# Whole filler chunks in steps of their own, a unit's turns in two steps, two banks for the last fillers, and residual loads spread over the late product

## The chip, the cores and the metric

The kernel runs on one core of one Trainium2 chip. The metric is the device time of one execution in microseconds (us), taken as the median of three runs. In the rows PE is the matrix engine TensorE (PEld its weight loads), DVE is VectorE, ACT is ScalarE, POOL is GpSimd, and SP is SyncE, which here issues most loads.

## The reference

One step of a decoder layer with two parallel branches, for a prompt of 16 learned and 1024 given rows and for 8 samples of one new row with 1024 past keys each. Cut to what matters here:

```python
def merge_residual(h, o_pool, o_attn, z_attn, w_out):
    return h + jnp.concatenate([o_pool, o_attn * jax.nn.silu(z_attn)], axis=-1) @ w_out
...
    idx, valid = indexer_select(qi, wi, ki, q_pos, n_sel)     # top 256 keys of each query
    s = jnp.einsum('btgrd,btkgd->btgrk', q, k_sel) * HEAD_DIM ** -0.5
    s = s - slopes * dist            # ALiBi; not selected or not visible: -inf
    p = jax.nn.softmax(s, axis=-1)
    o = jnp.einsum('btgrk,btkgd->btgrd', p, v_sel)
...
y_prompt = rmsnorm(merge_residual(hp, o_pool, o_attn, z_attn, w_out), final_norm_g)[:, 16:]
```

There are 8 query heads of 128 in two groups (4 heads to one key and value head), the model width is 2048, and w_out has 2048 rows: the first 1024 meet the pool branch, the last 1024 the attention branch.

## The kernel before

Everything up to 1277.89 us of the profiled run (input projections, indexer and top-k) is the same in both kernels. Then come four stages, in which each engine runs its own loop over one order of work that plain Python lists give at build time.

*Prompt attention.* Queries lie in nine tiles, from tile 8 (16 rows) and tile 7 (all 1024 keys in sight) down to tile 0 (128 keys). A *unit* v is one tile with one group of four heads; there are 18. Step k, from 0 to 78, works on head k % 4 of unit k // 4. `score(k)` is the product of queries and keys on TensorE (three passes that split each float into a high and a low part). `soft(k)` is what the others do: VectorE adds the distance term and takes the maximum (L1570, the *add*), ScalarE takes the exp (L1222), and two steps later the result is divided by its sum, on VectorE in even steps (L1537) and on ScalarE in odd ones (L1230). Six steps after a unit began, its probabilities are turned block by block of 128 keys: a *turn* is four transpositions (L1896) into bank 6 or 7 of the accumulator memory, ScalarE copies them out (L1208, `pts`), and a *weigh* multiplies them with the values into bank 2 (L1910). When a unit is done, VectorE's `gate` (L1548) multiplies bank 2 with the gate of the branch; it stands at the end of `soft` in step 4v+10 for unit v. The first weigh of a unit waits for the gate of the unit before. In the same steps, when k % 8 is 6, VectorE first makes `ql` (L1505), the low half of the next tile's queries.

*Fillers.* The product of the pool branch with the first half of w_out doesn't depend on the attention and is put between its steps. A *triple* is three matmuls (L695) for one of 8 slices of the contraction; eight triples make a *chunk* of 24 matmuls that accumulates in bank 3: 384, 384 and 280 columns for each of 16 output blocks. ScalarE copies a finished chunk to `stage` (L659); the next chunk waits for that. After the third chunk of a block, ScalarE and VectorE split the weights of the block after next (L626 and `out_lo`, L631), and the result goes to memory as a *part*. 216 triples run in the prompt stage, 96 in the sample stage (1613.60 to 1756.44 us), 72 as *last fillers* (1756.44 to 1800.48 us).

*Late product.* For 48 parts j the attention's half of w_out is multiplied (L2024), `join` adds the part (L1633), the sum is transposed (L2012, `turn_h`) and `add_residual` adds x (L1645). Its weights are split by ScalarE and VectorE (L641, L646). SyncE loads the parts (`load_part`, L961), three tiles of x for each of three chunks (`load_x`, L967), weights (L619) and the final norm's factors (L985), all in one order.

Of the kernel before, what the change touches and what calls it, by code (L numbers as in the profile page):

```python
# [17 lines left out]
ACT = mybir.ActivationFunctionType  # L18
# [4 lines left out]
META, SEQ, NSAMP = 16, 1024, 8  # L23
# [5 lines left out]
HEADS, KVH, HD = 8, 2, 128  # L29
# [10 lines left out]
HALF = KT // 2  # L40
NMAIN = C_QI // 128
NQI = IH * ID // 128
NOUT = D // 128
# [24 lines left out]
def keys_of(i):  # L68

    return min(128 * (i + 1), L)  # L70
# [33 lines left out]
def build(nc, io):  # L104
# [20 lines left out]
    with ExitStack() as top:  # L125
# [117 lines left out]
        S = {}  # L243
# [282 lines left out]
        def back_blocks(k):  # L526

            if k < LAG:
                return []
            v, r = divmod(k - LAG, 4)  # L530
            if v >= len(AUNITS) or r == 3:
                return []
            i = AUNITS[v][0]
            return [(v, j) for j in range(r * (i + 1) // 3, (r + 1) * (i + 1) // 3)]

        def gated_at(k):

# [1 line left out]
            return v if r == 0 and 0 <= v < len(AUNITS) else None  # L539

        LAST_K = NHEAD + LAG + 1
        FILLS = [("fill", n, c, k) for n in range(NOUT) for c in range(len(OUT_CHUNKS)) for k in range(HALF)]
        IN_PROMPT, IN_SAMPLES = 216, 96

        def prompt_order():

            fills = FILLS[:IN_PROMPT]
            first = 8
            cost = [0 if k < first else 350 + (keys_of(AUNITS[k // 4][0]) if k < NHEAD else 100) for k in range(LAST_K)]
            order, waiting, done, t = [], None, 0, 0  # L550
            for k in range(LAST_K):
                order.append(("score", k))
                if waiting:
                    order.append(waiting)
                    waiting = None
                if k < HALF:
                    order.append(("operand", k))
                until = len(fills) * sum(cost[:k + 1]) // sum(cost)
                blocks = back_blocks(k)
                here, share = fills[done:until], max(1, len(blocks))  # L560
                done = until
                for x in range(share):
                    if x < len(blocks):
                        order.append(("turn", *blocks[x], t))
                    if x == 0:
                        order.append(("soft", k))
                    order += here[x * len(here) // share:(x + 1) * len(here) // share]
                    if x < len(blocks):
                        if waiting:
                            order.append(waiting)  # L570
                        waiting = ("weigh", *blocks[x], t)
                        t += 1
            assert not waiting
            return order

        def sample_order():

            fills = FILLS[IN_PROMPT:IN_PROMPT + IN_SAMPLES]
            order, done = [], 0
            for count, what in ([(3, ("keys", m)) for m in range(NSAMP * KVH + 1)] + [(17, ("probs", 0)), (4, ("copied", 0))]  # L580
                                + [(3, ("values", b)) for b in range(NSAMP)]):
                order += fills[done:done + count] + [what]
                done += count
            return order + fills[done:]

        def last_order():

            fills = FILLS[IN_PROMPT + IN_SAMPLES:]
            order = []
            for k in range(HALF):  # L590
                order += [("operand", k)] + fills[k * len(fills) // HALF:(k + 1) * len(fills) // HALF]
            return order

        def loaded_blocks(p):

# [53 lines left out]
        def fill_act(act, n, c, k):  # L649

            if k < HALF - 1:
                return
            t0, tn = OUT_CHUNKS[c]
            act.wait_ge(S["o_mm"], 3 * n + c + 1)
            if c == 0 and n < 2:
                act.wait_ge(S["op_lo"], HALF)
            if c == 0 and n >= 2:
                act.wait_ge(S[f"stored{n % 2}"], 16 * (stored_blocks(n % 2) + n // 2))
            nc.scalar.activation(stage[:, n % 2, t0:t0 + tn], ps[:, 3, 0:tn], ACT.Copy).then_inc(S["o_kept"], 1)  # L659
# [24 lines left out]
        def fill_pe(pe, n, c, k):  # L684

            t0, tn = OUT_CHUNKS[c]
            if c == 0 and k == 0:
                pe.wait_ge(S["ow_lo"], n + 1)
            if n == 0 and c == 0:
                pe.wait_ge(S["op_lo"], k + 1)  # L690
                pe.wait_ge(S["abias"], 8)
            elif k == 0:
                pe.wait_ge(S["o_kept"], 3 * n + c)
            for w, x in ((whi, 0), (whi, 1), (wlo, 0)):
                last = nc.tensor.matmul(ps[:, 3, 0:tn], w[:, n % 2, k, :], opart[:, k, x, t0:t0 + tn],  # L695
                                        start=k == 0 and w is whi and x == 0, stop=k == HALF - 1 and w is wlo)
            if k == HALF - 1:
                last.then_inc(S["o_mm"], 1)
# [16 lines left out]
        def tiles_of(c):  # L715

            return [t for t in range(3 * c, 3 * c + 3)]
# [19 lines left out]
        def _(sp):  # L737
# [225 lines left out]
            def load_x(c):  # L963

                for t in tiles_of(c):
                    for r0, n, src in x_parts(t):
                        sp.dma_start(fh[r0:r0 + n, c % 2, t - 3 * c, :], src).then_inc(S[f"x_in{c}"], 16)  # L967

            late_weights(sp, 2)
            late_weights(sp, 3)  # L970
# [1 line left out]
            for p in range(2):  # L972
                sp.wait_ge(S[f"stored{p}"], 16 * (stored_blocks(p) + NOUT // 2))
            load_part(0)
            load_part(1)
            load_x(0)
            load_part(2)
            load_part(3)
            for j in range(PARTS):
                if j + 4 < PARTS:  # L980
                    late_weights(sp, j + 4)
                    load_part(j + 4)
                if j == 1:
# [1152 lines left out]
```

## Time and profile before

| | us |
|---|---|
| median of 3 runs (2031.62 to 2031.99) | 2031.95 |
| the profiled execution | 2034.64 |
| its span, from the first to the last instruction | 2032.9 |
| TensorE busy | 1887.0 (93%) |
| VectorE busy | 1003.9 (49%) |
| ScalarE busy | 595.2 (29%) |

The mean granted clock of TensorE is 0.974 of full speed. TensorE's share is high nearly everywhere, so the table alone doesn't say where time is lost; for that the stretches have to be read one at a time. Times within the run are given from the start of the span.

### The profile page before, as it was taken

What the parts mean: (1) busy time and instruction counts of PE and PEld (TensorE: products, weight loads), DVE (VectorE), ACT (ScalarE), POOL (GpSimd) and SP (SyncE); (2) the same over time, 40 slices, a digit from 0 to 9 for tenths busy, and PEclk for the clock granted to TensorE, in tenths of its full rate; (3) what the DMA queues carried; (4) which work ended last, traced back from release to release, by engine and by line L of the source; (5) the groups of instructions that cost most, each with busy time, mean ns of one, the idle gap of its engine ahead of it and who ended that gap; (6) DMA issues with size and microseconds to landing.
All of it is one profiled execution on the core that took longest, in us unless ns stands there. A gap on an engine that the chain in (4) does not pass through costs nothing.

```text
span 2032.9 us, 27737 instructions
## 1 busy us (share of the span) xinstructions
PE 1887.0 (93%) x11014; PEld 1711.4 (84%) x11014; DVE 1003.9 (49%) x1641; ACT 595.2 (29%) x885; POOL 220.6 (11%) x227
## 2 busy tenths in 40 slices
PE   5999989989999999999999999699998999888996
PEld 4999977868999999999999999377776766588996
DVE  6400148854666665656565655633334401134656
ACT  6211136741111111111111111544544421222333
POOL 5200000003000000223232410000000031000000
PEclk8999989999999999999999999789999999998998
DMA  6222143213322223232313231512222472366685
GB/s 227 54 85 73 42 94 84 55 44 85 93 81 66 66 69 106 69 125 68 131 62 131 63 127 48 167 43 84 84 73 84 131 244 74 123 229 189 198 234 189
DMA packets 255617, 218.13 MB, mean 107 GB/s; under 512 B 25496, under 2 KB 235664, under 8 KB 252143
## 3 DMA queue, kind: packets, MB, share of 16 engines
q1 hardware_dynamic: 236985, 152.37, 26.5%
q10 hardware_dynamic: 13230, 50.72, 6.6%
q0 software_dynamic: 5312, 13.83, 2.1%
q8 instruction: 59, 0.97, 0.2%
q14 instruction: 31, 0.25, 0.0%
HBM read 164.79 MB, written 52.54 MB: 107 GB/s over the span
## 4 chain that ended last, share of the span: by engine, by line
PE 81%; DVE 6%; ACT 4%; DMA 4%; issue 3%; SPq 2%; POOL 0%; DVEq 0%; ACTq 0%; POOLq 0%
PE ps L350 49%; PE ps L695 9%; PE ps L2024 7%; PE ps L1910 3%; PE ps L1882 3%; PE ps L1770 2%; PE ps L1896 2%; PE ps L1953 1%; DVE score L1415 1%; PE ps L1979 1%; PE ps L1841 1%; ACT stage L659 1%; DMA wraw<-w_out 1%; PE ps L1942 1%; ACT wraw L1063 1%
## 5 line engine op out<-in xcount | busy, mean ns | idle before, releaser
L350 PE MATMUL ps<-ahi,whi 128*128 128x350 f32 (+1 forms) x2112 | 463.8, 326 | 5.1 <-DVE wlo L328 2.7
L350 PE MATMUL ps<-alo,whi 128*128 128x350 f32 (+1 forms) x2112 | 461.5, 324 | 0.0
L350 PE MATMUL ps<-ahi,wlo 128*128 128x350 f32 (+1 forms) x2112 | 460.2, 324 | 0.0
L350 PEld LDWEIGHTS ps<-ahi,whi 128*128 128x128 f32 x2112 | 361.3, 190 | 8.6 <-ACT stage L507 3.0
L350 PEld LDWEIGHTS ps<-alo,whi 128*128 128x128 f32 x2112 | 362.3, 190 | 0.0
L350 PEld LDWEIGHTS ps<-ahi,wlo 128*128 128x128 f32 x2112 | 361.8, 190 | 0.0
L328 DVE TENSOR_TENSOR wlo<-wraw,whi 128x1024 fp32r<-128x1024 f32 x88 | 119.4, 1358 | 448.8 <-ACT whi L319 448.6
L695 PE MATMUL ps<-opart,whi 128*128 128x384 f32 (+1 forms) x768 | 205.0, 352 | 36.1 <-ACT stage L659 36.1
L319 ACT ACTIVATE whi<-wraw 128x1024 fp32r<-128x1024 f32 x88 | 93.3, 1061 | 379.1 <-PE ps L350 358.2
L1443 DVE MATCH_REPLACE8 score<-m,score 128x640 f32<-128x640 f32 (+6 forms) x224 | 204.3, 924 | 0.0
L1433 DVE MAX8 m<-score 128x8 f32<-128x640 f32 (+6 forms) x224 | 191.8, 926 | 16.1 <-POOL score L2058 15.8
L2024 PE MATMUL ps<-oattn,whi 128*128 128x384 f32 (+1 forms) x768 | 187.1, 330 | 7.8 <-DVE wlo L646 7.8
L695 PEld LDWEIGHTS ps<-opart,whi 128*128 128x128 f32 x768 | 128.3, 191 | 56.9 <-ACT stage L659 34.8
L505 ACT ACTIVATE stage<-ps 128x700 f32<-128x700 f32 (+1 forms) x45 | 34.0, 755 | 442.6 <-PE ps L350 442.5
L2024 PEld LDWEIGHTS ps<-oattn,whi 128*128 128x128 f32 x768 | 132.5, 190 | 8.7 <-DVE wlo L646 8.5
L1570 DVE CUSTOM_DVE_ANT_0 prob<-score,ps 16x1040 f32<-16x1040 f32 (+6 forms) x56 | 52.3, 934 | 152.5 <-PE ps L1896 92.2
L695 PE MATMUL ps<-opart,wlo 128*128 128x384 f32 (+1 forms) x384 | 124.8, 325 | 0.0
L2024 PE MATMUL ps<-oattn,wlo 128*128 128x384 f32 (+1 forms) x384 | 124.2, 323 | 0.0
L641 ACT ACTIVATE whi<-wraw 128x1024 fp32r<-128x1024 f32 x48 | 50.9, 1061 | 144.1 <-PE ps L2024 119.6
L1910 PE MATMUL ps<-pts,vtok 128*128 128x512 f32 (+1 forms) x180 | 83.1, 545 | 6.6 <-DVE osb L1548 2.6
L631 DVE TENSOR_TENSOR wlo<-wraw,whi 128x1024 fp32r<-128x1024 f32 x16 | 19.5, 1224 | 136.7 <-ACT whi L626 136.7
L1208 ACT ACTIVATE pts<-ps 128x512 f32<-128x512 f32 (+2 forms) x90 | 46.6, 518 | 128.4 <-PE ps L1896 128.3
(204 smaller groups left out, 2106.1 us busy)
## 6 DMA issues: line engine op xcount, KB each, us to landing
wraw<-w_in SPq DMA_DIRECT2D x88, 512.0 KB, 3.8
wraw<-w_out SPq DMA_DIRECT2D x64, 512.0 KB, 5.3
proj_scratch<-stage ACTq DMA_DIRECT2D x44, 524.0 KB, 2.7
part_scratch<-stage ACTq DMA_DIRECT2D x16, 524.0 KB, 2.8
xt<-x_prompt SPq DMA_DIRECT2D x7, 1024.0 KB, 5.8
fh<-x_prompt SPq DMA_DIRECT2D x7, 1024.0 KB, 10.0
y_prompt<-fh ACTq DMA_DIRECT2D x7, 1024.0 KB, 6.9
qraw<-proj_scratch SPq DMA_DIRECT2D x24, 256.0 KB, 4.4
```

Source lines behind the costliest of these rows:

```text
L319: nc.scalar.activation(hi[:, s, :, 0:width], wraw[:, 2 * p + s, :, 0:width], ACT.Copy).then_inc(S["w_hi"], 1)
L328: nc.vector.tensor_tensor(lo[:, s, :, 0:width], wraw[:, 2 * p + s, :, 0:width], hi[:, s, :, 0:width].bitcast(F32), ALU.subtract).then_inc( ...
L350: last = nc.tensor.matmul(ps[0:width, 3 * pair(n) + c, 0:tn], w[:, s, k, 0:width], m[:, a, t0:t0 + tn], start=(a == 0 and w is hi and m is ...
L641: nc.scalar.activation(whi[:, j % 2, :, :], wraw[:, j % 4, :, :], ACT.Copy).then_inc(S["lw_hi"], 1)
L695: last = nc.tensor.matmul(ps[:, 3, 0:tn], w[:, n % 2, k, :], opart[:, k, x, t0:t0 + tn], start=k == 0 and w is whi and x == 0, stop=k == H ...
L1208: nc.scalar.activation(pts[0:kn, t % 2, 0:w], ps[0:kn, 6 + t % 2, 0:w], ACT.Copy).then_inc(S["pt_copied"], 1)
L1433: x = nc.vector.max(m8[0:r, m, :], score_of(t)[0:r, :])
L1443: x = nc.vector.match_replace(score_of(t)[0:r, :], m8[0:r, m, :], score_of(t)[0:r, :], NEG_TAKEN)
L1570: nc.vector.tensor_tensor_reduce(x, dist_of(i)[0:n, :], psf[0:n, o:o + w], 1.0, NEG_TAKEN, ALU.add, ALU.max, peak).then_inc(S["abias"], 1)
L1882: last = nc.tensor.matmul(psf[0:n, o + c:o + c + cw], q[:, (u // KVH) % 2, 4 * g + r, 0:n], m[:, g, c:c + cw], start=m is akh and q is qh, ...
L1910: nc.tensor.matmul(ps[:, 2, 0:4 * n], vtok[0:kn, j, 128 * g:128 * g + 128], pts[0:kn, t % 2, 0:4 * n], start=j == 0, stop=j == i).then_inc ...
L2024: last = nc.tensor.matmul(ps[:, j % 3, 0:tn], w[:, j % 2, k, :], oattn[:, k, x, t0:t0 + tn], start=k == 0 and w is whi and x == 0, stop=k ...
```

## The change

*Prompt.* A unit's turns lie in two steps (4v+6 and 4v+7) where they lay in three. Fillers run as whole chunks and only in steps without turns (4v+8 and 4v+9); some of these get none. *Samples.* Whole chunks stand before every third key step, three before the probabilities, one before the copy and two among the values. *Last fillers.* The chunks use banks 3 and 7 in turn, and a chunk waits for the copy of the one before the last. *Late product.* SyncE issues the three tiles of x for the first chunk before part 1, where they stood after it, and the tiles of the other chunks one at a time.

```diff
             v, r = divmod(k - LAG, 4)
-            if v >= len(AUNITS) or r == 3:
+            if v >= len(AUNITS) or r >= 2:
                 return []
             i = AUNITS[v][0]
-            return [(v, j) for j in range(r * (i + 1) // 3, (r + 1) * (i + 1) // 3)]
+            return [(v, j) for j in range(r * (i + 1) // 2, (r + 1) * (i + 1) // 2)]
...
-        FILLS = [("fill", n, c, k) for n in range(NOUT) for c in range(len(OUT_CHUNKS)) for k in range(HALF)]
-        IN_PROMPT, IN_SAMPLES = 216, 96
+        FILLS = [[("fill", n, c, k) for k in range(HALF)] for n in range(NOUT) for c in range(len(OUT_CHUNKS))]
+        IN_PROMPT, IN_SAMPLES = 27, 12
...
-            fills = FILLS[:IN_PROMPT]
-            first = 8
-            cost = [0 if k < first else 350 + (keys_of(AUNITS[k // 4][0]) if k < NHEAD else 100) for k in range(LAST_K)]
+            free = [k for k in range(HALF + 1, LAST_K) if not back_blocks(k)]
+            cost = [350 + (keys_of(AUNITS[k // 4][0]) if k < NHEAD else 100) for k in free]
...
-                for x in range(share):
-                    if x < len(blocks):
-                        order.append(("turn", *blocks[x], t))
+                if not blocks:
+                    order.append(("soft", k))
+                for x, block in enumerate(blocks):
+                    order.append(("turn", *block, t))
                     if x == 0:
                         order.append(("soft", k))
-                    order += here[x * len(here) // share:(x + 1) * len(here) // share]
-                    if x < len(blocks):
-                        if waiting:
-                            order.append(waiting)
-                        waiting = ("weigh", *blocks[x], t)
-                        t += 1
+                    if waiting:
+                        order.append(waiting)
+                    waiting = ("weigh", *block, t)
+                    t += 1
+                if k in free:
+                    until = IN_PROMPT * sum(cost[:free.index(k) + 1]) // sum(cost)
+                    for chunk in FILLS[done:until]:
+                        order += chunk
+                    done = until
...
+            before = ([("keys", m) for m in (1, 4, 7, 10, 13, 16)] + [("probs", 0)] * 3 + [("copied", 0)]
+                      + [("values", b) for b in (3, 6)])
...
+        def fill_bank(q):
+
+            return 7 if q >= IN_PROMPT + IN_SAMPLES and q % 2 else 3
...
             elif k == 0:
-                pe.wait_ge(S["o_kept"], 3 * n + c)
+                q = 3 * n + c
+                pe.wait_ge(S["o_kept"], q - (q > IN_PROMPT + IN_SAMPLES))
...
             load_part(0)
+            for t in range(3):
+                load_x(0, t)
             load_part(1)
-            load_x(0)
             load_part(2)
             load_part(3)
...
-                if j == 1:
-                    load_x(1)
+                if j in (5, 7, 9):
+                    load_x(1, (j - 5) // 2)
+                if j == 11:
                     sp.dma_start(fg[:, :], fin_g.partition_broadcast(128)).then_inc(S["fg_in"], 16)
                 if j == NOUT + 10:
                     sp.wait_ge(S["y_out0"], 16 * 3)
-                    load_x(2)
+                if NOUT + 10 <= j < NOUT + 13:
+                    load_x(2, j - NOUT - 10)
```

TensorE's order in step 22, the first turn step of unit 4 (tile 6, 896 keys), from behind the score on. Before, with what each row waits for in brackets:

```order
L1896 MATMUL ps<-cst,prob 128x128 [waits pt_copied,normed1,normed0]
L1896 MATMUL ps<-cst,prob 128x128 x3
L695 MATMUL ps<-opart,whi 128x384 x2
L695 MATMUL ps<-opart,wlo 128x384
L695 MATMUL ps<-opart,whi 128x280 [waits o_kept]
L695 MATMUL ps<-opart,whi 128x280
L695 MATMUL ps<-opart,wlo 128x280
L1896 MATMUL ps<-cst,prob 128x128 [waits pt_copied]
L1896 MATMUL ps<-cst,prob 128x128 x3
L695 MATMUL ps<-opart,whi 128x280 x2
L695 MATMUL ps<-opart,wlo 128x280
```

Two more triples of 280 columns follow there, and then the unit's first weigh, which waits for `gated` and `pt_copied`. In the changed kernel the same step from behind the score to the next score reads (the lines have moved by 11):

```order
L1907 MATMUL ps<-cst,prob 128x128 [waits pt_copied,normed1,normed0]
L1907 MATMUL ps<-cst,prob 128x128 x3
L1907 MATMUL ps<-cst,prob 128x128 [waits pt_copied]
L1907 MATMUL ps<-cst,prob 128x128 x3
L1921 MATMUL ps<-pts,vtok 128x512 [waits gated,pt_copied]
L1907 MATMUL ps<-cst,prob 128x128 [waits pt_copied]
L1907 MATMUL ps<-cst,prob 128x128 x3
L1921 MATMUL ps<-pts,vtok 128x512 [waits pt_copied]
L1893 MATMUL ps<-akh,qh 128x512 [waits abias]
```

The fillers between the turns are gone, a third turn has come into the step, and the first weigh stands directly behind two turns.

SyncE's order at the start of the late product, where `part` is the stored filler result, `fh` takes x, `wraw` the weights and `fg` the final norm's factors. Before:

```order
L961 DMA part<-part_scratch 128x384 x2
L967 DMA fh<-meta_tokens 16x2048
L967 DMA fh<-x_prompt 112x2048
L967 DMA fh<-x_prompt 128x2048 x2
L961 DMA part<-part_scratch 128x384 x2
L619 DMA wraw<-w_out 128x8x128
L961 DMA part<-part_scratch 128x384
L619 DMA wraw<-w_out 128x8x128
L961 DMA part<-part_scratch 128x384
L967 DMA fh<-x_prompt 128x2048 x3
L985 DMA fg<-final_norm_g 128x2048
L619 DMA wraw<-w_out 128x8x128
```

And in the changed kernel, to the third weight block:

```order
L970 DMA part<-part_scratch 128x384
L975 DMA fh<-meta_tokens 16x2048
L975 DMA fh<-x_prompt 112x2048
L975 DMA fh<-x_prompt 128x2048 x2
L970 DMA part<-part_scratch 128x384 x3
L626 DMA wraw<-w_out 128x8x128
L970 DMA part<-part_scratch 128x384
L626 DMA wraw<-w_out 128x8x128
L970 DMA part<-part_scratch 128x384
L626 DMA wraw<-w_out 128x8x128
```

Part 1 has moved behind the three tiles of x, and the second three tiles with `fg` have left the place between the second and the third block of weights.

## Rows read from the trace of the kernel before

**Rows 1.** The page's first part: busy us, share of the span, instructions.

```profile
PE 1887.0 (93%) x11014; PEld 1711.4 (84%) x11014; DVE 1003.9 (49%) x1641; ACT 595.2 (29%) x885; POOL 220.6 (11%) x227
```

**Rows 2.** Windows by stage: length; busy us by engine; PEclk, DMA share, GB/s.

```profile
1330.15:1613.60 283.45, 258.95 (x1384) 206.58 (x1383) 104.13 (x317) 136.99 (x279) 4.35 (x8) 0.99 0.27 78
...
1756.44:1800.48 44.04, 36.69 (x218) 34.37 (x217) 12.68 (x13) 13.38 (x18) 0.00 (x0) 1.00 0.58 183
```

**Rows 3.** TensorE's waits, the four stages in turn: us in total, times, longest.

```profile
PE ps L695 <- ACT stage L659: 21.3, 18, 2.2
...
PE ps L695 <- ACT stage L659: 6.9, 10, 1.7
...
PE ps L695 <- ACT stage L659: 7.4, 8, 3.3
...
PE ps L2024 <- DVE wlo L646: 7.8, 2, 6.5
PE ps L2012 <- DVE stage L1633: 2.4, 1, 2.4
```

**Rows 4.** Timeline of steps 22 and 23: start, us, what [idle before].

```profile
1410.21 0.57 PE L1882 MATMUL ps<-akh,qh 128*128 128x512 f32 x2
...
1411.43 0.60 PE L1896 MATMUL ps<-cst,prob 128*128 128x128 f32 x4
1411.63 1.09 DVE L1570 CUSTOM_DVE_ANT_0 prob<-score,ps 128x896 f32<-128x896 f32 x1 [2.82 <-PE ps L1882]
...
1411.79 0.59 PE L695 MATMUL ps<-opart,whi 128*128 128x384 f32 x2
...
1413.62 1.22 DVE L1505 TENSOR_TENSOR ql<-qin,qh 128x1024 fp32r<-128x1024 f32 x1
...
1414.76 0.68 DVE L1548 TENSOR_TENSOR osb<-ps,zbuf 128x512 f32<-128x512 f32 x1
...
1415.43 0.42 PE L695 MATMUL ps<-opart,whi 128*128 128x280 f32 x2
...
1415.81 0.42 PE L695 MATMUL ps<-opart,whi 128*128 128x280 f32 x2
...
1418.28 1.02 PE L1910 MATMUL ps<-pts,vtok 128*128 128x512 f32 x2
...
1419.14 0.60 PE L1896 MATMUL ps<-cst,prob 128*128 128x128 f32 x4
...
1419.77 0.60 ACT L1208 ACTIVATE pts<-ps 128x512 f32<-128x512 f32 x1 [3.93 <-PE ps L1896]
...
1422.22 0.58 ACT L1208 ACTIVATE pts<-ps 128x512 f32<-128x512 f32 x1
```

**Rows 5.** VectorE by form, 1357.6 to 1616: busy us, mean ns | idle before.

```profile
L631 DVE TENSOR_TENSOR wlo<-wraw,whi 128x1024 fp32r<-128x1024 f32 x8 | 9.8, 1224 | 11.5 <-ACT whi L626 11.5
...
L1570 DVE CUSTOM_DVE_ANT_0 prob<-dist,ps 128x256 f32<-128x256 f32 x8 | 3.4, 420 | 14.0 <-PE ps L1896 8.0 <-PE ps L1882 6.0
```

**Rows 6.** TensorE's timeline after one wait, and the window behind it.

```profile
1354.88 0.59 PE L695 MATMUL ps<-opart,whi 128*128 128x384 f32 x2 [2.20 <-ACT stage L659]
...
1356.40:1359.80 3.40, 3.40 (x11) 2.92 (x10) 0.54 (x1) 0.00 (x0) 0.00 (x0) 0.50 0.15 59
```

**Rows 7.** TensorE's timeline between two chunks of the last fillers.

```profile
1782.01 0.51 PE L695 MATMUL ps<-opart,whi 128*128 128x384 f32 x2
1782.36 0.34 PE L695 MATMUL ps<-opart,wlo 128*128 128x384 f32 x1
1783.28 0.53 PE L695 MATMUL ps<-opart,whi 128*128 128x280 f32 x2 [0.58 <-ACT stage L659]
```

**Rows 8.** Timeline at the start of the late product.

```profile
1811.54 0.49 PE L2012 MATMUL ps<-cst,stage 128*128 128x128 f32 x3
...
1817.52 0.56 DVE L1645 TENSOR_TENSOR fh<-ps,fh 128x384 f32<-128x384 f32 x1 [5.50 <-DMA fh<-x_prompt]
```

**Rows 9.** VectorE's waits, 1330.15 to 1613.60: us in total, times, longest.

```profile
DVE prob L1570 <- PE ps L1896: 93.8, 15, 11.9
```

More of the change, by code:

```diff
@@ L557, in prompt_order @@
                     order.append(("operand", k))
-                until = len(fills) * sum(cost[:k + 1]) // sum(cost)
                 blocks = back_blocks(k)
-                here, share = fills[done:until], max(1, len(blocks))
-                done = until
-                for x in range(share):
-                    if x < len(blocks):
-                        order.append(("turn", *blocks[x], t))
+                if not blocks:
+                    order.append(("soft", k))
+                for x, block in enumerate(blocks):
+                    order.append(("turn", *block, t))
@@ L565, in prompt_order @@
                     if x == 0:
                         order.append(("soft", k))
-                    order += here[x * len(here) // share:(x + 1) * len(here) // share]
-                    if x < len(blocks):
-                        if waiting:
-                            order.append(waiting)
-                        waiting = ("weigh", *blocks[x], t)
-                        t += 1
-            assert not waiting
+                    if waiting:
+                        order.append(waiting)
@@ L574, in prompt_order @@
+                    waiting = ("weigh", *block, t)
[5 more added lines that the diff above has]
+                    done = until
+            assert not waiting and done == IN_PROMPT
             return order
         def sample_order():
-            fills = FILLS[IN_PROMPT:IN_PROMPT + IN_SAMPLES]
-            order, done = [], 0
@@ L580, in sample_order @@
[L580 to L584, printed above, removed]
+            before = ([("keys", m) for m in (1, 4, 7, 10, 13, 16)] + [("probs", 0)] * 3 + [("copied", 0)]
+                      + [("values", b) for b in (3, 6)])
@@ L586, in last_order @@
+            order, done = [], IN_PROMPT
+            for what in ([("keys", m) for m in range(NSAMP * KVH + 1)] + [("probs", 0), ("copied", 0)]
+                         + [("values", b) for b in range(NSAMP)]):
+                for _ in range(before.count(what)):
+                    order += FILLS[done]
+                    done += 1
+                order.append(what)
+            assert done == IN_PROMPT + IN_SAMPLES
+            return order
         def last_order():
-            fills = FILLS[IN_PROMPT + IN_SAMPLES:]
@@ L589, in last_order @@
             order = []
-            for k in range(HALF):
-                order += [("operand", k)] + fills[k * len(fills) // HALF:(k + 1) * len(fills) // HALF]
-            return order
+            for k, chunk in enumerate(FILLS[IN_PROMPT + IN_SAMPLES:]):
+                order += ([("operand", k)] if k < HALF else []) + chunk
+            return order
+        def fill_bank(q):
+            return 7 if q >= IN_PROMPT + IN_SAMPLES and q % 2 else 3
         def loaded_blocks(p):
@@ L658, in fill_act @@
                 act.wait_ge(S[f"stored{n % 2}"], 16 * (stored_blocks(n % 2) + n // 2))
-            nc.scalar.activation(stage[:, n % 2, t0:t0 + tn], ps[:, 3, 0:tn], ACT.Copy).then_inc(S["o_kept"], 1)
+            nc.scalar.activation(stage[:, n % 2, t0:t0 + tn], ps[:, fill_bank(3 * n + c), 0:tn],
+                                 ACT.Copy).then_inc(S["o_kept"], 1)
             if c == len(OUT_CHUNKS) - 1:
@@ L692, in fill_pe @@
             elif k == 0:
-                pe.wait_ge(S["o_kept"], 3 * n + c)
+                q = 3 * n + c
+                pe.wait_ge(S["o_kept"], q - (q > IN_PROMPT + IN_SAMPLES))
             for w, x in ((whi, 0), (whi, 1), (wlo, 0)):
-                last = nc.tensor.matmul(ps[:, 3, 0:tn], w[:, n % 2, k, :], opart[:, k, x, t0:t0 + tn],
+                last = nc.tensor.matmul(ps[:, fill_bank(3 * n + c), 0:tn], w[:, n % 2, k, :], opart[:, k, x, t0:t0 + tn],
                                         start=k == 0 and w is whi and x == 0, stop=k == HALF - 1 and w is wlo)
@@ L961, in load_part, with load_x @@
                 sp.dma_start(part[:, j % 4, 0:tn], part_d[128 * n:128 * n + 128, t0:t0 + tn]).then_inc(S[f"part_in{j % 4}"], 16)
[L963 to L967, printed above, removed]
+            def load_x(c, t):
+                for r0, n, src in x_parts(3 * c + t):
+                    sp.dma_start(fh[r0:r0 + n, c % 2, t, :], src).then_inc(S[f"x_in{c}"], 16)
             late_weights(sp, 2)
```

## The prediction

> **What bounds the kernel now.** I read the page's line of engines first: TensorE is busy 93% of the span and VectorE 49% [rows 1], so what counts is time in which TensorE waits, and the change can only add or remove such time. Then the windows by stage and TensorE's waits in each. The change touches four stages: the prompt attention from k=10 on (1330.15 to 1613.60, 283.45 us [rows 2]), the samples up to 1756.44, the last fillers (44.04 us [rows 2]) and the first 50 us of the late product. In the first three the wait that leads is the same: a filler that opens a chunk finds bank 3 not yet copied out by ScalarE, 18 times 21.3 us, 10 times 6.9 us and 8 times 7.4 us. In the late product it is the split weights, 7.8 us in two waits, and one transposition, 2.4 us [rows 3].
>
> How much of the prompt stretch is not work? Prices come from the timeline of steps 22 and 23 [rows 4]: a score at 896 keys is 1411.43-1410.21 = 1.22, a turn 1411.79-1411.43 = 0.36, a weigh 1419.14-1418.28 = 0.86, a filler triple of 280 columns 1415.81-1415.43 = 0.38. A triple of 384 columns is 1.5 times the 0.35 between two rows of which the first has two matmuls: 0.53 [rows 7]. The stretch holds 34,816 keys of scores (six at 1024, then eight steps each at 896, 768 and so on down to 128): 47.4 us in proportion. The 72 full turns are 25.9, the 72 full weighs 61.9, the nine small blocks of tile 8 I put at 0.5 each (an estimate from these), the fillers 135 x 0.53 + 72 x 0.38 = 98.9. Sum 238.6, so **45 us of 283.45 are overhead** before; 21.3 of it are the 18 waits.
>
> **Part 1, the prompt.** The order shows what changes: the fillers leave the steps with turns, and a unit's turns stand in two such steps with only a score beside them.
>
> *The first weigh of a unit.* It must wait for VectorE's gate of the unit before, since both use bank 2. In step 22 the gate ends at 1414.76+0.68 = 1415.44, which is 4.01 us after the first turn began [rows 4]. Before, five filler triples and a second turn lay between. Now two turns lie there, 0.72 us, so TensorE stands about 3.3 us. VectorE can't be earlier: its first operation in the step, the add, started at 1411.63, when the score ended, and it had itself waited 2.82 us for it [rows 4]. Of the 4.01, ql (the low half of the next tile's queries) is 1414.76-1413.62 = 1.14 and stands in every second unit only; without it the stall is about 2.2. The add and the normalisation shrink with the keys (the add 1.09 at 896 [rows 4], 0.42 at 256 [rows 5]). For units 1 to 16, two each at 1024 keys down to 128, I take 2.5, 2.25, 2.0, 1.75, 1.55, 1.3, 1.2 and 1.05: 27 us. Seven units with ql: 8 us more. In six units the step before ends with a chunk that closes an output block, and then VectorE first has out_lo: it waited for it 11.5/8 = 1.4 and worked 1.22 [rows 5], together 2.7, of which the score covers 1.2 at most and 0.35 at 256 keys; 1.8 each, 11 us. **46 us.** Bounds: none if the gate came early (rival B), 60 if nothing shrinks with the keys (16 x 2.2 + 8 + 6 x 2.7).
>
> *The second turn step.* Two banks hold the turned blocks, and the second turn's copy stands behind the exp and, in odd steps, the normalisation on ScalarE: in step 23 it ended at 1422.22+0.58 = 1422.80, 3.66 us after the turn at 1419.14; the first copy ended at 1420.37 [rows 4]. With two turns in a row the first weigh is ready after 0.72 and starts at 1.23 (0.5 lost); it and the third turn end at 2.45, the next weigh starts at 3.66 (1.2 lost). 1.7 at 896 keys, a little more at 1024, falling with the exp to about 0.3 at 128; 15 units, **18 us** (0 to 26, if all were as at 896).
>
> *Smaller terms.* The 27 chunks each need an entry behind a score, 0.08, and turn and weigh now change places without a filler between, 0 to 0.1 x 72: **5 us** (2 to 10), with the two free steps that get no filler. *The clock.* After an idle stretch of 2.20 us that ended at 1354.88, the granted clock was 0.50 for 3.4 us [rows 6]; but the last fillers' longest wait, 3.3 us, left their window at 1.00 [rows 2, 3]. About 12 of the new stalls are over 2 us; I let 8 of them be followed by such a fall, 1.7 us lost if TensorE works all through it, 1.4 as part of it is waiting again: **11 us** (0 to 25).
>
> *Against it*, the 45 us of before go: whole chunks in one step make no waits for bank 3 but at their start, and there ScalarE has had a step's time. So 46+18+5+11 = 80 against 45; with one filler triple more in the stretch **+36 us**.
>
> **Part 2, the samples.** The ten waits, 6.9 us [rows 3], and ten re-entries at 0.17: now other chunks stand before whole key or value steps, which cover the copy. Two boundaries remain inside the three chunks before probs. **-7 us** (0 to -8).
>
> **Part 3, the last fillers.** A boundary costs 1783.28-1782.36 = 0.92 where 0.17 is one matmul [rows 7]; eight waits of 7.4 [rows 3] and eight entries make 8.8. Two banks let the next chunk start while ScalarE copies. **-9 us**, and nothing if ScalarE is late by a whole chunk, which takes 4.2 us against its copy of about 0.5. A rule points the other way. The Trainium skill, "TensorE: Matmul & The Clock Gate", section "HAM oscillation — how this bites in real kernels", says of a kernel that runs its contraction without breaks that a second accumulator buffer gave no further gain; by it this part would be 0 and my sum 9 higher. The eight waits in this trace are against it.
>
> **Part 4, the late product.** Before, its three waits are 10.2 us [rows 3]. Parts 0 and 1 were loaded first; the residual rows of the first chunk (3 MB) landed after them, and the add of x stood 5.50 us until 1817.52 [rows 8]. Now part 1 is issued behind those 3 MB. The transposition of part 1, which began at 1811.54 [rows 8], must wait until about 1818, some 6.5 us. Spreading the second chunk's 3 MB over parts 5, 7 and 9 should end the 6.5-us wait for weights. 10.2 against 6.5: **-4 us** (0 to -12).
>
> Sum: +36-7-9-4 = **+16**. The profiled run of before took 2034.64 (span 2032.9), 2.7 above the median 2031.95; the sum is of differences, so I set it on the median: **2048 us**.
>
> **The rivals.**
> *A, the clock falls at nearly all stalls.* The half clock of [rows 6] is for it, the 1.00 of the last fillers against it. If all 12 long stalls and eight of the turn steps each cost 1.7 us, that is 34 us in place of 11: 2071.
> *B, faster: VectorE comes early.* VectorE's add waited 93.8 us in 15 waits for turns [rows 9]; turns that end a step sooner free the prob buffer and take these away. If the gate then stood ready, the 46 would shrink. Against it: in the step of the gate it waits for the score (2.82 in step 22), which TensorE issues only then. It decides from where the first weighs lose under about 1.6 us each, not 2.9, which takes the sum below -4. At 1.5 each (22 less), and with a third of the turn steps' loss and of the clock's gone (10 less): 2016.
> *C, it balances.* No fall of the clock and no price for handing over, 16 less: 2032, no change (2028 to 2036).
> *D, part 1 overtakes x.* If the small load lands among the larger ones, the late product loses no 6.5 us there and keeps its clock (1.7 us): 2040. The Trainium skill, "DMA: Bandwidth & Descriptors", section "Queues, rings and completion order", says that completion is not first in, first out per issuing engine, though each DMA engine takes descriptors in ring order; the first half would let it. In this trace x, issued after the two parts, landed after them, which tells neither.
> *E, two banks give nothing*: 9 more, 2057; that is the rule of part 3.
>
> **How the numbers follow.** Chances: forecast 0.50 (its own range 2038 to 2058), A 0.12, B 0.17, C 0.13, D 0.06, E 0.02. A measurement of this kernel tells about 0.2%, 4 us, from no change. Slower are the forecast, A, D, E and a third of C: 0.74; same is the rest of C, 0.09; faster is B, 0.17. The range leaves out B's lower part and A's upper: 2030 to 2066.
>
> **What would show it.** TensorE's waits of the prompt: weighs waiting for the gate's output some 40 to 50 us in 16 waits, weighs waiting for ScalarE's copy of pts near 18, and hardly a filler waiting for the stage; clock below 0.97 in that window. Last fillers near 35 us without waits. In the late product a wait of some 6 us before the second transposition, for the load of part 1. I am wrong if the weigh's waits for the gate stay under 25 us, if the prompt's 45 us of overhead turn out to be mostly the 21.3 and something that the new order keeps, or if the second transposition follows the first without a long wait.

## The result and the profile after

The changed kernel takes 2063.3 us (median of four runs, 2062.19 to 2063.57) against 2031.97: a ratio of 1.0147, with a 95% interval of 1.0129 to 1.0165. It is 31 us slower, 15 us more than forecast and inside the range. The profiled execution took 2062.19 us with a span of 2060.4, 27.5 above the span of before.

The page's line of engines, to set against [rows 1]: TensorE works 14 us more than before on the same 11014 instructions, which is already a sign of a slower clock.

```profile
PE 1901.4 (92%) x11014; PEld 1723.2 (84%) x11014; DVE 1002.2 (49%) x1641; ACT 595.5 (29%) x885; POOL 220.9 (11%) x227
```

The windows by stage say where the 27.5 us are. First the kernel before, cut at its last weigh (1611.60), the start of the last fillers and the start of the late product; columns as in [rows 2].

```profile
1330.15:1611.60 281.45, 256.95 (x1372) 204.91 (x1372) 103.44 (x316) 136.99 (x279) 4.35 (x8) 0.99 0.27 79
1611.60:1756.40 144.80, 136.91 (x701) 87.12 (x699) 13.68 (x29) 31.08 (x42) 30.17 (x56) 1.00 0.44 137
1756.40:1800.40 44.00, 36.65 (x218) 34.31 (x218) 12.68 (x13) 13.38 (x18) 0.00 (x0) 1.00 0.58 183
1800.40:2032.90 232.50, 204.45 (x1298) 200.61 (x1297) 128.35 (x187) 70.22 (x76) 0.00 (x0) 0.95 0.71 217
```

The changed kernel, cut at the same places of its program:

```profile
1326.05:1656.20 330.15, 275.14 (x1339) 214.23 (x1339) 103.47 (x316) 137.03 (x279) 4.64 (x8) 0.92 0.23 67
1656.20:1798.40 142.20, 139.35 (x737) 92.91 (x735) 13.57 (x29) 31.46 (x43) 30.17 (x56) 1.00 0.45 140
1798.40:1832.90 34.50, 34.50 (x218) 34.49 (x217) 12.60 (x13) 13.62 (x18) 0.00 (x0) 1.00 0.75 234
1832.90:2060.40 227.50, 203.39 (x1298) 200.26 (x1296) 128.33 (x187) 70.23 (x76) 0.00 (x0) 0.95 0.74 222
```

The prompt stretch is 48.7 us longer, though it holds 11 filler triples fewer (192 for 203): seven at 0.53 and four at 0.38, 5.2 us, have moved behind the last weigh. So the prompt loses 54 us at equal work. The samples' stretch is 2.6 shorter with these triples in it, the last fillers 9.5, the late product 5.0. Together that makes 31.6; the changed kernel also reached step 10 earlier by 4.1 us in this execution (2.1 of them ahead of step 0, where both kernels are the same), and 27.5 are left. PEclk of the prompt has fallen from 0.99 to 0.92.

TensorE's waits in the changed kernel, for the prompt, the samples and the first 50 us of the late product (us in total, times, longest); L1921 is the weigh, L1907 the turn, L2023 `turn_h`. Among the last fillers there is none.

```profile
PE ps L1921 <- DVE osb L1559: 33.6, 12, 4.4
PE ps L1921 <- ACT pts L1219: 14.4, 26, 1.6
PE ps L1907 <- issue: 6.8, 4, 3.3
...
PE ps L704 <- ACT stage L666: 1.8, 3, 0.7
...
PE ps L2023 <- DVE stage L1644: 6.3, 2, 5.5
```

The 21.3 us of fillers waiting for bank 3 in the prompt [rows 3] are gone. In their place stand 33.6 us before 12 first weighs, 14.4 us before weighs that wait for a copy, and 6.8 us before four turns.

The timeline of steps 22 and 23, which answers to [rows 4]:

```profile
1416.21 1.03 PE L1907 MATMUL ps<-cst,prob 128*128 128x128 f32 x8
1416.41 1.09 DVE L1581 CUSTOM_DVE_ANT_0 prob<-score,ps 128x896 f32<-128x896 f32 x1 [2.76 <-PE ps L1893]
...
1418.40 1.22 DVE L1516 TENSOR_TENSOR ql<-qin,qh 128x1024 fp32r<-128x1024 f32 x1
1419.53 0.68 DVE L1559 TENSOR_TENSOR osb<-ps,zbuf 128x512 f32<-128x512 f32 x1
...
1420.36 1.10 PE L1921 MATMUL ps<-pts,vtok 128*128 128x512 f32 x2 [3.12 <-DVE osb L1559]
...
1421.30 0.60 PE L1907 MATMUL ps<-cst,prob 128*128 128x128 f32 x4
...
1421.73 1.02 PE L1921 MATMUL ps<-pts,vtok 128*128 128x512 f32 x2
...
1424.67 1.04 PE L1907 MATMUL ps<-cst,prob 128*128 128x128 f32 x8
...
1425.95 1.13 PE L1921 MATMUL ps<-pts,vtok 128*128 128x512 f32 x2 [0.25 <-ACT pts L1219]
...
1427.75 1.07 ACT L1219 ACTIVATE pts<-ps 128x512 f32<-128x512 f32 x2
...
1428.39 1.12 PE L1921 MATMUL ps<-pts,vtok 128*128 128x512 f32 x2 [0.87 <-ACT pts L1219]
...
1429.35 0.60 PE L1907 MATMUL ps<-cst,prob 128*128 128x128 f32 x4
```

In step 22 two turns begin at 1416.21; the gate (L1559) ends at 1419.53+0.68 = 1420.21, 4.00 us later, and the weigh at 1420.36 has waited 3.12. Nothing on VectorE is slow here: the add starts when the score ends, ql stands before the gate, and all of it takes what it took before. TensorE merely has nothing left to do meanwhile. In step 23 the weigh at 1428.39 waited 0.87 for the second copy, which ended only at about 1428.2.

### The profile page after: what moved, and what is told of

It is laid out like the page before. It is cut to its first block, busy times and chain, and to the rows that moved or that the text cites. A ratio compares the mean times of both kernels' runs of the same rounds, so it can differ in the third digit from the quotient of the medians.

```text
span 2060.4 us, 27737 instructions
## 1 busy us (share of the span) xinstructions
PE 1901.4 (92%) x11014; PEld 1723.2 (84%) x11014; DVE 1002.2 (49%) x1641; ACT 595.5 (29%) x885; POOL 220.9 (11%) x227
## 4 chain that ended last, share of the span: by engine, by line
PE 81%; DVE 7%; ACT 4%; issue 3%; DMA 2%; SPq 2%; DVEq 0%; ACTq 0%
PE ps L350 48%; PE ps L704 9%; PE ps L2035 8%; PE ps L1921 4%; PE ps L1893 3%; PE ps L1781 2%; DVE score L1426 1%; PE ps L1990 1%; PE ps L1964 1%; PE ps L1907 1%; PE ps L1852 1%; PE ps L1953 1%; DVE prob L1581 1%; PE ps L2023 1%; ACT wraw L1074 1%
## 5 line engine op out<-in xcount | busy, mean ns | idle before, releaser
L1444 DVE MAX8 m<-score 128x8 f32<-128x640 f32 (+6 forms) x224 | 191.8, 926 | 17.3 <-POOL score L2069 17.1
L704 PE MATMUL ps<-opart,whi 128*128 128x384 f32 (+1 forms) x768 | 191.6, 336 | 1.8 <-ACT stage L666 1.8
L1921 PE MATMUL ps<-pts,vtok 128*128 128x512 f32 (+1 forms) x180 | 98.2, 633 | 52.1 <-DVE osb L1559 33.6
L704 PEld LDWEIGHTS ps<-opart,whi 128*128 128x128 f32 x768 | 136.0, 192 | 10.5 <-issue 6.4
L1921 PEld LDWEIGHTS ps<-pts,vtok 128*128 128x128 f32 x180 | 33.1, 223 | 64.9 <-issue 34.7
```

What stands on the lines that cost most here:

```text
L704: last = nc.tensor.matmul(ps[:, fill_bank(3 * n + c), 0:tn], w[:, n % 2, k, :], opart[:, k, x, t0:t0 + tn], start=k == 0 and w is whi and ...
L1444: x = nc.vector.max(m8[0:r, m, :], score_of(t)[0:r, :])
L1921: nc.tensor.matmul(ps[:, 2, 0:4 * n], vtok[0:kn, j, 128 * g:128 * g + 128], pts[0:kn, t % 2, 0:4 * n], start=j == 0, stop=j == i).then_inc ...
```

## The experiments

My theory was that the loss in the prompt is two waits, for the gate and for the copies, and the half clock that follows long stalls; and that the other three stages gain what their waits were. The rivals: VectorE and ScalarE are a chain that can't go faster whatever is moved; the turns in two steps are dear by themselves; or the whole chunks are. Medians are of four or more runs, ratios against the kernel before on the same chip.

| kernel | us | ratio (95% interval) |
|---|---|---|
| a1 before's prompt, the rest as changed | 2009.61 | 0.9881 (0.9856 to 0.9907) |
| a2 changed, gate one step earlier | 2015.36 | 0.9913 (0.9888 to 0.9939) |
| a3 changed, copies ahead of the exp | 2050.34 | 1.0092 (1.0067 to 1.0118) |
| a4 before, turns in two steps | 2040.52 | 1.0034 (1.0017 to 1.0051) |
| b1 a2 and a3 together | 2004.79 | 0.986 (0.9836 to 0.9883) |
| b2 b1, part 1 ahead of x | 2001.61 | 0.9844 (0.9821 to 0.9868) |
| b3 a1, part 1 ahead of x | 2005.65 | 0.9867 (0.9843 to 0.989) |
| b4 b2, a chunk in each step ahead of turns | 1995.6 | 0.9813 (0.979 to 0.9837) |
| c1 a2, fillers spread in triples | 2000.63 | 0.9834 (0.9808 to 0.986) |
| c2 changed, a chunk ahead of the first weigh | 2012.53 | 0.9891 (0.9863 to 0.992) |
| c3 changed, idle work in seven stalls | 2052.37 | 1.0083 (1.0058 to 1.0108) |
| d1 c1, half chunks per step, part 1 ahead of x | 1989.35 | 0.9791 (0.9772 to 0.9809) |

**a1: which stage loses.** The order of the prompt is that of before, all else is as changed.

```diff
-            free = [k for k in range(HALF + 1, LAST_K) if not back_blocks(k)]
...
+            fills = [x for chunk in FILLS[:IN_PROMPT] for x in chunk]
...
-            if v >= len(AUNITS) or r >= 2:
+            if v >= len(AUNITS) or r == 3:
```

> The changed kernel with the prompt order of before (turns in three steps, triples spread over all steps); samples, last fillers and residual loads as changed. Theory (all of the loss is in the prompt, the three side edits keep their gains wherever the prompt ends): by the two traces -6.8, -9.5 and -5.0, so about 2011 us, faster than before. Rival (the side edits only won because the prompt had ended late and had used up waits that would come anyway): near 2032.

2009.61 us. The three edits outside the prompt give their 22 us wherever the prompt ends (22.3 by the windows, at equal work), and the prompt alone costs about 54.

**a2: the gate.** One number moves the gate of a unit from step 4v+10 to 4v+9.

```diff
-            v, r = divmod(k - LAG - 4, 4)
+            v, r = divmod(k - LAG - 3, 4)
```

> The changed kernel with the gate of unit v on VectorE one step earlier, in step 4v+9, where the unit's last weigh is already done; TensorE's order is untouched. Theory (the first weigh of a unit waits for a gate that stands behind the same step's add, and stalls over 2 us bring half clock): the 36 us of waits for the gate go, about 8 us of waits for the copy of the first turn take their place, and about 10 us of lost clock come back: 2025 us (2015 to 2035). Rival (VectorE and ScalarE as a chain are the bound of the turn steps, the gate is only the last of it): a wait of the same length for another operand, 2055 or more.

2015.36 us, 48 less by this line, where some 38 were expected: the waits for copies grew by 1.7 us only, and not by 8. Its waits in the prompt, and the window from step 10 to the last weigh:

```profile
PE ps L1921 <- ACT pts L1219: 16.1, 40, 1.2
PE ps L1907 <- issue: 6.8, 4, 3.3
...
1324.16:1609.30 285.14, 261.89 (x1340) 205.41 (x1339) 102.73 (x314) 136.95 (x279) 4.64 (x8) 0.96 0.27 78
```

No wait for the gate is left, no wait of the same length has come in its place, and PEclk is 0.96 where it was 0.92. The rival of an unbreakable chain falls. The waits account for 33.6+14.4-16.1 = 32 of the 48 us; the rest fits the clock: 0.08 of 330 us against 0.04 of 285, 15 us. Most of what is left at half clock is one stretch in the turn steps of tile 8, where the longest wait is 1.01 us:

```profile
1327.90:1345.10 17.20, 16.19 (x64) 13.61 (x64) 3.78 (x10) 4.40 (x11) 0.00 (x0) 0.51 0.00 1
```

**a3: the copies.** ScalarE copies the second turn before it takes the exp.

```diff
-                    if x == 0:
+                    if x == min(1, len(blocks) - 1):
                         order.append(("soft", k))
```

> The changed kernel with the step's exp and normalisation on ScalarE behind the second turn's copy in place of behind the first. Theory (the second turn step loses its 16 us to the copy that stands behind exp and normalisation): some 10 us of it go, 2053 us. Rival (what is taken from the copies is lost again, since exp, the division and so the gate and the next turns come later): 2063 or more.

2050.34 us, 13 less: as expected. The waits for copies fell from 14.4 to 6.4 us, and those for the gate grew a little, from 33.6 to 36.5; that the step's soft part now starts later would explain it.

```profile
PE ps L1921 <- DVE osb L1559: 36.5, 14, 4.3
...
PE ps L1921 <- ACT pts L1219: 6.4, 19, 1.0
```

**a4: the turns alone.** The kernel before with a unit's turns in two steps and its triples spread as they were.

```diff
-            if v >= len(AUNITS) or r == 3:
+            if v >= len(AUNITS) or r >= 2:
...
-            return [(v, j) for j in range(r * (i + 1) // 3, (r + 1) * (i + 1) // 3)]
+            return [(v, j) for j in range(r * (i + 1) // 2, (r + 1) * (i + 1) // 2)]
```

> The kernel before with one edit: a unit's turns in two steps; the fillers stay spread in triples over all steps, those with turns included. Theory (what costs is that no filler covers the gate and the copies): within 5 us of before, 2032 to 2037. Rival (two turn steps are dear by themselves, since VectorE and ScalarE cannot serve them in time): 2047 or more.

2040.52 us, 8.5 over before: between the two. Two of its waits, for bank 3 and for the gate, from 1324 to 1645 (the last 23 us of this belong to the samples):

```profile
PE ps L695 <- ACT stage L659: 18.7, 21, 2.8
PE ps L1910 <- DVE osb L1548: 8.1, 9, 1.9
```

Even with fillers between, two turn steps leave the gate late by 8.1 us in nine waits (2.6 us in three before). My 5 us were too few, but this is a sixth of the prompt's 54. The rest comes with the order of the fillers as long as the gate stands at its old place; c1 shows what the order costs with an early gate. The new order with turns in three steps was not run.

**b1: both waits.** The edits of a2 and a3 together.

> The changed kernel with both edits: the gate in step 4v+9, and the exp and normalisation behind the second turn's copy. Theory (two separate waits of TensorE): with the gate early the trace still shows 17.6 us of waits for copies in 41 waits; some 10 us of them go, 2005 us (2001 to 2010). Rival (once the gate is early the later exp is itself on the path): 2012 or more.

2004.79 us. Alone they gave 47.9 and 13.0, together 58.5: two separate waits.

**b2 and b3: part 1.** The load of part 1 goes back ahead of the residual rows, on b1 and on a1.

```diff
             load_part(0)
+            load_part(1)
             for t in range(3):
                 load_x(0, t)
-            load_part(1)
```

> The same, and part 1 is loaded before the residual rows of the first chunk, as in the kernel before; the second and third chunks stay spread. Theory (part 1 stands behind 3 MB of x, a wait of 5.5 us before the second transposition, and half clock for 6.8 us after it): 5 to 8 us less than without, 1998 us. Rival (the wait only moves to the residual add and then to the third transposition, as it did before the change): 2004 or more.

> The prompt order of before, the other three stages as changed, and part 1 loaded before the residual rows. Theory: 5 to 8 us less than the 2009.6 without the last edit, 2003 us. Rival: 2009 to 2010.

3.2 and 4.0 us less: between theory and rival. The second figure is the less sure, since a1 and b3 ran on different chips and the intervals of their ratios overlap. In the changed kernel `join` of part 1 waited until 1849.84 for its load and TensorE stood 5.46 us before the second transposition:

```profile
1849.84 0.56 DVE L1644 TENSOR_TENSOR stage<-ps,part 128x384 f32<-128x384 f32 x1 [8.51 <-DMA part<-part_scratch]
...
1850.45 0.90 PE L2023 MATMUL ps<-cst,stage 128*128 128x128 f32 x3 [5.46 <-DVE stage L1644]
```

In b2 that wait is gone, but the residual add now waits 6.17 us for x, and the third transposition 3.10 for what follows it, so half of the wait has moved as the rival had it:

```profile
1795.21 0.56 DVE L1656 TENSOR_TENSOR fh<-ps,fh 128x384 f32<-128x384 f32 x1 [6.17 <-DMA fh<-x_prompt]
...
1796.35 0.55 PE L2023 MATMUL ps<-cst,stage 128*128 128x128 f32 x3 [3.10 <-DVE stage L1644]
```

**b4: steps with nothing ahead of a turn.** In the changed kernel steps 57, 61 and 65 give TensorE only a score of about 0.3 us, and steps 73 and 74 nothing. This is the first of the four turns that wait behind them (in steps 58, 62, 66 and 75):

```profile
1605.49 1.22 DVE L638 TENSOR_TENSOR wlo<-wraw,whi 128x1024 fp32r<-128x1024 f32 x1 [4.18 <-ACT whi L633]
...
1606.63 0.41 DVE L1581 CUSTOM_DVE_ANT_0 prob<-dist,ps 128x256 f32<-128x256 f32 x1
...
1607.34 0.61 ACT L1241 ACTIVATE prob<-prob,ast 128x384 f32<-128x384 f32 x1 [1.40 <-DVE ast L1542]
...
1608.06 0.63 PE L1907 MATMUL ps<-cst,prob 128*128 128x128 f32 x4 [3.28 <-issue]
```

The profile names no releaser for 3.28 us. The rows ahead show one: VectorE was kept by out_lo (1.22 us from 1605.49), its add came at 1606.63, and ScalarE's normalisation of the unit ended at 1607.34+0.61 = 1607.95, 0.11 ahead of the turn. The experiment gives steps 57, 61, 65 and 73 a chunk each, among others.

```diff
-            cost = [350 + (keys_of(AUNITS[k // 4][0]) if k < NHEAD else 100) for k in free]
+            cost = [int(k % 4 == 1 or k % 8 == 4) for k in free]
```

> As the kernel with early gate, copies first and part 1 first, but the 27 chunks of the prompt stand in every step 4v+9, the last before a unit's turns, and in every other step 4v+8, in place of by the number of keys. Theory (a turn waited 6.8 us in four steps of short tiles for probabilities not yet normalised, because the step ahead of it held nothing but a score of 0.3 us): 5 to 8 us less, 1991 us. Rival (the chunk is missed in the step that it leaves): no less than without.

1995.6 us, 6.0 less, and those waits of turns are gone.

**c1: triples in place of chunks**, with the gate early. The order of fillers is that of before (as in a1), the turns stay in two steps.

> The changed kernel with the gate in step 4v+9, turns still in two steps, but the prompt's fillers in triples spread over all steps as before, in place of whole chunks in free steps. Theory (with the gate early, whole chunks and spread triples have waits of about the same size: some 19 us for bank 3 there, 24 us for copies and normalisation here): 2015 us, within 8 of the kernel with the early gate alone. Rival (whole chunks in steps of their own are themselves the loss): under 2005. Other rival (whole chunks are the gain, and only the late gate hid it): over 2025.

2000.63 us, 14.7 less than a2: here my theory fell and the rival was right. The waits from 1324 to 1605, and the window from step 10 to the last weigh:

```profile
PE ps L704 <- ACT stage L666: 17.6, 19, 2.8
PE ps L1907 <- issue: 1.5, 3, 0.7
...
1328.55:1601.80 273.25, 254.61 (x1370) 203.55 (x1369) 103.25 (x314) 136.68 (x279) 4.34 (x8) 0.99 0.28 81
```

One of the waits for bank 3, 1.0 us, lies ahead of the window; within it the waits are 18.2 us against 22.9, some 5 less, as I had reckoned. But I had left two things out. A turn followed by another turn or a weigh takes 1421.73-1421.30 = 0.43 in the timeline of the changed kernel, where one followed by a filler takes 0.36 [rows 4]: 0.08 for each of 72 turns (the median over all undisturbed ones), 6 us. And the clock holds, 0.99 for 0.96, some 8 us. That is the stretch of 17 us shown with a2: with triples between the turns, the same steps run at full clock.

```profile
1328.55:1351.00 22.45, 19.25 (x124) 16.15 (x123) 7.53 (x20) 10.02 (x23) 0.00 (x0) 1.00 0.05 12
```

These three come to 19 us, some 4 more than was measured.

**c2: cover in place of an earlier gate.** In the units' first turn steps 15 chunks stand ahead of the first weigh: 11 behind the second turn, and four, with short tiles, behind the step's only turn.

```diff
-            free = [k for k in range(HALF + 1, LAST_K) if not back_blocks(k)]
+            free = [k for k in range(HALF + 1, LAST_K) if k % 4 == 2 or k % 4 == 1 and k > 44]
...
+                here = FILLS[done] if k in free else []
+                done += k in free
...
+                    if x == 1:
+                        order += here
+                        here = []
...
+                order += here
```

> The changed kernel with the gate left in step 4v+10, but 18 of the 27 whole chunks of the prompt stand between a unit's second turn and its first weigh, the other nine in the steps 4v+9 of short tiles. Theory (the first weigh lacks cover, 4.2 us of fillers hide the gate as the early gate does): the waits for the gate go and the clock holds, 2020 us (2010 to 2032), some of the gain given back to waits in steps that are now empty. Rival (the gate only comes later when the chunk is ahead of it, since ScalarE and VectorE then have the chunk's copy too): 2045 or more.

2012.53 us. The gate is as late as in the change, and no wait for it is left. Turns that wait for normalisation are what the emptied steps cost:

```profile
PE ps L1907 <- issue: 9.9, 9, 1.5
```

**c3: the clock by itself.** Matmuls with no use fill seven of the stalls.

```diff
+                if j == 0 and v in BUSY:      # BUSY = {2: 16, 3: 6, 4: 13, 5: 13, 6: 12, 8: 18, 10: 18}
+                    pe.wait_ge(S["o_kept"], chunks)
+                    for _ in range(BUSY[v]):
+                        nc.tensor.matmul(ps[:, 3, 0:384], akh[:, 0, 0:128], akh[:, 1, 0:384], start=True, stop=True)
                 pe.wait_ge(S["pt_copied"], t + 1)
```

> The changed kernel with 96 matmuls added that compute nothing that is used (6 to 18 in each of seven units, 0.175 us each, 16.8 us in all), put where TensorE stands before a unit's first weigh. Theory (a stall of over 2 us is followed by half clock, and this is the second part of the loss): the added work fits into the waits, the half clock behind these seven stalls goes, 2050 us (2046 to 2057), faster with more work. Rival (the half clock belongs to the turn steps whether TensorE waits there or not, or costs nothing as it falls on waits): 2060 to 2066. Other rival (added work delays the chain behind it): 2070 or more.

2052.37 us: more work, and 11 us less. The changed kernel's window from 1357 to 1580, which holds all seven stalls:

```profile
1357.00:1580.00 223.00, 187.59 (x914) 143.11 (x912) 70.23 (x189) 95.06 (x176) 4.64 (x8) 0.95 0.24 70
```

The same stretch of c3, 10.0 us shorter with 97 matmuls more in the records, and its waits for the gate:

```profile
1357.00:1570.00 213.00, 194.28 (x1011) 154.02 (x1009) 70.21 (x189) 95.31 (x176) 4.65 (x8) 1.00 0.25 74
...
PE ps L1925 <- DVE osb L1559: 16.9, 12, 3.1
```

The waits fell by the 16.7 us that the work took, so the work itself cost nothing, and PEclk went from 0.95 to 1.00. At 0.95 a tenth of 223 us is at half clock, 22 us, and 11 us of it are lost where TensorE works: that is the measured gain. The half clock in this stretch follows TensorE's stalls, not the turn steps. Two limits: a stall doesn't always bring it (3.12 us in step 22, and from 1367.4 to 1445.8 the granted clock is 1.00), and the half clock of tile 8's steps came in a2 without a stall over 1.01 us.

**d1: what follows from all of it.** Triples spread, turns in two steps, gate early, part 1 first, and each step's triples in multiples of four.

```diff
-                until = len(fills) * sum(cost[:k + 1]) // sum(cost)
+                until = len(fills) * sum(cost[:k + 1]) // sum(cost) // 4 * 4
```

> The kernel with triples spread over all steps, turns in two steps and the gate in step 4v+9, with part 1 loaded before the residual rows, and with the triples of each step rounded to multiples of four, so that a chunk ends at the end of a step and the next score covers its copy. Theory (fillers between the turns cover gate, copies and normalisation; the 17.6 us of waits for bank 3 come from chunks that end in the middle of a step): some 12 us of those waits go and 3 to 4 us with part 1, so 1985 us (1981 to 1990). Rival (coarser steps leave some turn steps without enough fillers, and what bank 3 gives the copies take): 1996 or more.

1989.35 us, 2.1% less than before and the fastest here. Its waits from 1324 to 1600:

```profile
PE ps L1907 <- issue: 8.6, 7, 3.1
PE ps L1921 <- ACT pts L1219: 3.4, 10, 0.7
PE ps L704 <- ACT stage L666: 2.2, 2, 1.6
```

The wait for bank 3 has fallen from 17.6 to 2.2 us, and two thirds of that have come back, as turns that wait for normalisation (1.5 to 8.6) and weighs that wait for copies (0.2 to 3.4). Of the 11.3 us less than c1, 3 to 4 are those of part 1 by b2 and b3; the rounding was not run by itself.

## Why the prediction was right, and where its sizes were off

*The mechanism.* The forecast was slower, with the loss in the prompt and gains in the other three stages, and that is what the windows and a1 show. The time itself lies beyond the forecast's own range (2038 to 2058) and nearer to rival A's 2071 than to 2048; the wider range holds it because it reaches to 2066, into A's side. The gate's end, forecast 4.01 us after the first turn and 3.3 of stall in step 22, came at 4.00 and 3.12.

*The prompt: what failed.* Forecast 80 us of overhead against 45, measured 98 against 44. (330.15 less the work, which is 238.6 less the 6.7 of 15 triples that the forecast's stretch held more; and before, 281.45 less 237.1.) **The step that failed is that all of the 45 us of before would go.** I had read 45 as waits and falls of the clock. But the waits before were 24 us (21.3 for bank 3 and, by the first two rows below, 3.1 before weighs) and its two falls, 6.8 us at half clock (the one of [rows 6] and the third row), cost 3.4 at most; the other 16 lie inside the prices, which are those of the best cases in one step, and they didn't go with another order. In c1, with 18.2 us of waits, one fall of 1.7 and ten triples more, the same reckoning leaves 17 (273.25-236.7-18.2-1.7). Only some 28 us could go, not 45, and 80 against 28 is +52; measured is 54 at equal work. The prediction had named this among the signs that it was wrong: some 37 of the 44 are the 21.3 and the 16 that the new order keeps.

```profile
PE ps L1910 <- DVE osb L1548: 2.6, 3, 1.3
PE ps L1910 <- ACT pts L1208: 0.5, 2, 0.3
...
1342.80:1346.20 3.40, 3.40 (x13) 3.01 (x13) 0.00 (x0) 0.12 (x1) 0.00 (x0) 0.51 0.02 5
```

The terms themselves:

- First weighs: 46 forecast, 33.6 in 12 waits measured. In steps 34 and 42 the copy ended after the gate, and their 1.6 and 1.4 us count with the copies; with short tiles part of the wait turned up before turns instead, as the rows of b4 show.
- Second turn step: 18 forecast, 14.4 measured, with those 3.0 us of the first turn step.
- Turns waiting for normalisation: not foreseen, 6.8. I had counted two free steps without a filler, where the order has eleven, and priced them at next to nothing; b4 got 6.0 back.
- Handing over: 5 forecast, 6 measured for the turns alone.
- The clock: 11 forecast, in a range to 25. What is left of 98 after 55 of waits, 16 of price and 6 of handing over is 21, and PEclk bounds it by 26. It is about half way to rival A. c3 shows 11 of it directly; the rest is argued, not shown. The forecast and rival A both tied the half clock to long stalls; in tile 8's steps it needs none: a2 keeps it with no stall over 1.01 us there, and c1 doesn't have it.

That these sum to 82, close to the 80 forecast, hides that three of them are off by a quarter or more.

*Samples and last fillers.* -16 forecast; -12.1 in the windows, and -17.3 at equal work. The two banks took the last fillers from 44.00 to 34.50 with no wait left, so the Trainium skill's remark that a second accumulator buffer gave no further gain in a kernel of another form ("TensorE: Matmul & The Clock Gate", section "HAM oscillation — how this bites in real kernels") does not hold for this stage, and rival E is out.

*The late product.* -4 forecast, -5.0 measured, with the wait for part 1 where it was put (5.46 us, 6.5 forecast). Rival D is out: issued behind x, part 1 landed behind x too, and its `join` waited until 1849.84.

*Rival B*, an early gate by itself, did not come: in the step of the gate the add waited for the score (2.76 us in step 22, 2.82 before), as argued. a2, which moves the gate by the program, came out near B's 2016 with 2015.36, but by other terms: B left some 24 us of waits for the gate, a2 has none of them and 22.9 us of others. That the two agree is luck.

*Rival C* would have needed no loss by the clock, which c3 rules out.

## What to carry to other kernels

Work that fills gaps belongs where something is waited for; taken out to make neat blocks of it, it uncovers waits that it hid, and the clock adds its part. When the program moves one half of a dependence earlier (here the turns, which end a step sooner), look for the other half that still stands at its old place: the gate was left a step behind the work that it needs, and one number was worth 48 us. And where a buffer's release is the wait, place the boundary at the end of a step that is followed by other work (d1), rather than the whole block apart.

## What the runs showed of the hardware

Adding 16.8 us of useless matmuls made the kernel 11 us faster, because the granted clock stayed at full (2.4 GHz) over a stretch that had held some 22 us at half (1.2 GHz). In a2 17 us ran at half in steps of small turns and weighs without any wait over 1.01 us; with other matmuls between the turns (c1) the same steps ran at full. And four transpositions took 0.36 us ahead of a filler but 0.43 ahead of another turn or a weigh; what in the engine takes it, no run here tells.
